# Order of the high and low products in the column units of a decoder layer

**Trace summary.** One profiled execution on the slowest core, in us unless ns is written; L12 is line 12 of the kernel. 1 busy time (PEld: TensorE's weight loads), 2 busy tenths in 40 slices (PEclk: granted clock), 3 DMA queues, 4 the chain that ended last, 5 costly groups with the idle time before them and its releaser, 6 DMA issues.

```text
span 1917.7 us, 27093 instructions
## 1 busy us (share of the span) xinstructions
PE 1893.5 (99%) x9554; PEld 1601.4 (84%) x9554; DVE 1174.1 (61%) x1351; ACT 924.2 (48%) x1074; POOL 66.8 (3%) x105
## 2 busy tenths in 40 slices
PE   8999999999999999999999999999999999999997
PEld 7888888888888888888888888888888888888885
DVE  6645555565656888875555676556545655565674
ACT  5544444545445555564444564344434443444563
POOL 1010000000000100000000000100000000000010
PEclk9999999999999999999999999999999999999999
DMA  6665555665555555555565566555555565556553
GB/s 227 206 229 180 175 175 173 209 211 196 195 190 185 202 172 186 181 175 193 186 208 196 176 200 220 196 186 189 190 193 188 183 197 190 182 180 202 177 182 125
DMA packets 99949, 364.62 MB, mean 190 GB/s; under 512 B 11544, under 2 KB 11688, under 8 KB 99464
## 3 DMA queue, kind: packets, MB, share of 16 engines
q1 hardware_dynamic: 96624, 351.32, 55.1%
q0 software_dynamic: 2960, 12.36, 2.0%
q10 hardware_dynamic: 304, 0.12, 0.0%
HBM read 361.60 MB, written 3.70 MB: 190 GB/s over the span
## 4 chain that ended last, share of the span: by engine, by line
PE 90%; DVE 5%; ACT 2%; issue 2%; DMA 1%; DVEq 0%; SPq 0%; ACTq 0%
PE ps L1402 25%; PE ps L1422 17%; PE ps L1423 17%; PE ps L1424 17%; PE ps L1404 13%; DVE w_lo L678 1%; ACT w_hi L317 1%; DVE xs L875 1%; DMA w_raw<-w_stream 1%; PE ps L1578 0%; DVE rg L986 0%; DVE x_sq L725 0%; DVE x_tok L1276 0%; DVE z L989 0%; DVE act L995 0%
## 5 line engine op out<-in xcount | busy, mean ns | idle before, releaser
L678 DVE TENSOR_TENSOR w_lo<-w_raw,w_hi 128x1024 fp32r<-128x1024 f32 x662 | 820.1, 1245 | 596.1 <-ACT w_hi L317 593.1
L317 ACT ACTIVATE w_hi<-w_raw 128x1024 fp32r<-128x1024 f32 x662 | 693.5, 1057 | 701.7 <-PE ps L1424 483.0
L1402 PE MATMUL ps<-act,w_hi 128*128 128x512 f32 x2320 | 822.3, 399 | 0.9 <-DVE act L1121 0.9
L1404 PE MATMUL ps<-act,w_lo 128*128 128x256 f32 x2320 | 649.1, 280 | 0.0
L1422 PE MATMUL ps<-w_hi,act 128*128 128x512 f32 x1344 | 525.9, 391 | 1.9 <-DVE act L1121 1.5
L1402 PEld LDWEIGHTS ps<-act,w_hi 128*128 128x128 f32 x2320 | 435.7, 188 | 107.4 <-issue 2.3
L1423 PE MATMUL ps<-w_lo,act 128*128 128x512 f32 x1344 | 524.0, 390 | 0.0
L1424 PE MATMUL ps<-w_hi,act 128*128 128x512 f32 x1344 | 523.9, 390 | 0.0
L1404 PEld LDWEIGHTS ps<-act,w_lo 128*128 128x128 f32 x2320 | 437.6, 189 | 0.5
L1422 PEld LDWEIGHTS ps<-w_hi,act 128*128 128x128 f32 x1344 | 252.9, 188 | 56.3 <-DVE w_lo L678 2.0
L1424 PEld LDWEIGHTS ps<-w_hi,act 128*128 128x128 f32 x1344 | 252.8, 188 | 52.9
(11 more groups left out here) (217 smaller groups left out, 841.5 us busy)
## 6 DMA issues: line engine op xcount, KB each, us to landing
w_raw<-w_stream SPq DMA_DIRECT2D x662, 512.0 KB, 3.3
a_rows<-decay_rows POOLq DMA_DIRECT2D x8, 512.0 KB, 5.9
x_T<-x_in SPq DMA_DIRECT2D x4, 512.0 KB, 8.2
x_tok<-x_tok_in POOLq DMA_DIRECT2D x4, 512.0 KB, 5.7
out<-x_tok SPq DMA_DIRECT2D x3, 512.0 KB, 2.8
bias<-bias_rows POOLq DMA_DIRECT2D x8, 128.0 KB, 3.9
gain_mix<-gains_in POOLq DMA_DIRECT2D x1, 1024.0 KB, 7.4
gain_mlp<-gains_in POOLq DMA_DIRECT2D x1, 1024.0 KB, 6.8
```

What stands on the lines that cost most here:

```text
L317: act.activation(whi[:, s, :], raw[:, s, :], ACT.Copy).then_inc(hi_ready, 1)
L678: dve.tensor_tensor(wlo[:, s, :], raw[:, s, :], whi[:, s, :], ALU.subtract)\
L1402: pe.matmul(out_, whi[:, s, at_:at_ + P], a.rearrange("p a t -> p (a t)"), start=first and i == 0, stop=False)
L1404: mm = pe.matmul(out_[:, T:2 * T], wlo[:, s, at_:at_ + P], a[:, 0, :], start=False, stop=last and i == len(kts) - 1)
```

**Starting point.**

- time, median of 3 runs: 1919.25 us (1919.09 to 1919.42)
- profiled execution, its time: 1919.52 us
- profiled execution, its span: 1917.7 us
- TensorE matmul (PE) busy: 1893.5 us, 99%
- TensorE weight load (PEld) busy: 1601.4 us, 84%
- VectorE (DVE) busy: 1174.1 us, 61%
- ScalarE (ACT) busy: 924.2 us, 48%
- granted TensorE clock, mean: 0.996
- chain that ended last: PE 90%, DVE 5%, ACT 2%, issue 2%, DMA 1%

**Computes.**

```python
D_MODEL = 2048; BATCH = 1; SEQ = 256; DEPTH = 1; D_FF = 4 * D_MODEL
...
h = rms_norm(x, g_mix_pre[i])
proj = jnp.einsum("bsd,de->bse", h, w_in[i])
...
merged = (g_a * jnp.einsum("bse,ed->bsd", y_attn, w_br_attn[i])
          + g_m * jnp.einsum("bse,ed->bsd", y_ssm, w_br_ssm[i])
          + g_c * jnp.einsum("bse,ed->bsd", y_sc, w_br_conv[i]))
x = x + rms_norm(jnp.einsum("bsd,de->bse", merged, w_out[i]), g_mix_post[i])
hm = rms_norm(x, g_mlp_pre[i])
u = jnp.square(jax.nn.relu(jnp.einsum("bsd,df->bsf", hm, w_mlp_up[i])))
x = x + rms_norm(jnp.einsum("bsf,fd->bsd", u, w_mlp_down[i]), g_mlp_post[i])
gate = jax.nn.sigmoid(jnp.einsum("bsd,de->bse", rms_norm(x, g_ple_pre[i]), w_ple_gate[i]))
emb = jnp.einsum("bsk,kd->bsd", p[i].astype(x.dtype), w_ple_proj[i])
x = x + rms_norm(gate * emb, g_ple_post[i])
```

**Patch.** In a column unit, for each tile of inputs, the products of the high weights of both column tiles are issued first, and then the products of the low weights of both. The order was high(0), low(0), high(1), low(1), and becomes high(0), high(1), low(0), low(1). The products, their operands, the banks and the signal after the last one are the same. In the stage `dt`, with one column tile, the order is as it was.

```diff
                 for i, kt in enumerate(kts):
                     if split is not None:
                         pe.wait_ge(turned_lo, split + kt + 1)
+                    a = act_of(kt)
                     for t in range(tiles):
                         at_ = place(i, t)
-                        out_ = bank[2 * g + t]
-                        a = act_of(kt)
-                        pe.matmul(out_, whi[:, s, at_:at_ + P], a.rearrange("p a t -> p (a t)"),
+                        pe.matmul(bank[2 * g + t], whi[:, s, at_:at_ + P], a.rearrange("p a t -> p (a t)"),
                                   start=first and i == 0, stop=False)
-                        mm = pe.matmul(out_[:, T:2 * T], wlo[:, s, at_:at_ + P], a[:, 0, :],
+                    for t in range(tiles):
+                        at_ = place(i, t)
+                        mm = pe.matmul(bank[2 * g + t][:, T:2 * T], wlo[:, s, at_:at_ + P], a[:, 0, :],
                                        start=False, stop=last and i == len(kts) - 1)
                 return mm
```

**Effect.** Run time stayed within half a per cent, down by 0.35%.

The changed kernel takes 1912.67 us (median of 7, 1911.67 to 1913.39), the kernel before 1919.18 us on the same occasions (median of 7, 1918.27 to 1920.78). The ratio is 0.9965, with a 95% interval of 0.9956 to 0.9974: faster by 0.35%, or 6.5 us. The spans of the profiled executions are 1917.7 and 1911.3 us, 6.4 us apart.

The account below looks back on a forecast made before the run. The prediction took TensorE, busy 99% at full clock, as the bound. A group of 2 x 0.227 + 2 x 0.120 = 0.693 us in either order meant no change: 1919.3 us, range 1908 to 1933 us.

Parts of the forecast that it names:

- the likeliest case: Whole kernel: time within 0.2% of the kernel before, the change being worth nothing; chance 0.54.
- TensorE bounds the kernel and nothing is removed or added: Where the change acts: TensorE busy 99% of the span at full clock; 2,304 pairs keep their weight loads and columns.
- a fixed 13 ns sits on every product, whatever its neighbours: Column units: 0.213 + 0.013 us per long product, 0.107 + 0.013 per short, so 0.693 us a group in either order.
- the 0.347 us a pair: Column units: nine pairs start within 3.12 us; less 0.227 us for a long product, 0.120 us remains for a short one.
- The fear on the slow side: Two short products in a row: each group exposes 0.068 us of load, 78 us in all, about 1998 us; slower 0.26.
- The way to faster that was named: Column units: spacing two products into the same bank saves 6 ns a pair, 14 us, about 1905 us; faster 0.2.

**Why the prediction missed the gain.**

The forecast was no change, 1919.3 us with a range of 1908 to 1933; measured were 1912.67 us, ratio 0.9965 (0.9956 to 0.9974). The time lies in the range, but the likeliest case was the wrong one.

- **The main cause of the outcome** is the succession of long products (512 columns) and short ones (256) on TensorE. Long, short, long, short runs in one of two modes, each of which lasts through a whole stretch: a group of four costs 693.3 ns in the fast mode and 706.6 ns in the slow one. Long, long, short, short costs 696.6 to 697.4 ns a group in the five longest stretches. In the second, third and fourth block of the MLP the change turned 90.44 us (slow mode) into 89.16 or 89.17 us, in the first it turned 74.96 us (fast mode) into 75.32 us. The slow mode filled more of the kernel: of the nine stretches of 100 products or more, seven with 2,432 products were slow and two with 608 fast. So the sum is a gain, 6.4 us of span.
- **That the lengths are the cause, and not the banks or the loads,** is shown by four runs. With the lengths in the new order and as many products right behind another of the same bank as before the change, the kernel took 1912.33 us. With long and short alternating, but each short product in the other bank than the long one before it, it took 1918.84 us, and with the short product in the other half of its bank 1919.02 us. With the loads in the new order and the lengths in the old one it took 1919.51 us. The kernel before took 1919.26 to 1919.28 us beside them.
- **That TensorE bounds the kernel and nothing is removed or added** was right. The counts are the same, PE is busy 99% of the span, and the gain is all in the distance between products.
- **That a fixed 13 ns sits on every product, whatever its neighbours, so that a group costs 0.693 us in either order,** is the step that failed. The fixed part is real where all products are equally long: 226.7 ns for 512 columns in the row units, and 120.0 ns for 256 columns when every high product was cut in two (1936.04 us in all, about 1937 expected). For mixed lengths it doesn't hold. Over 693.3 ns a group (twice 226.7 and twice 120.0), the old order pays 13.3 ns more in its slow mode, the new order 3.3 ns, and a kernel that regroups every second group 10 ns.
- **How the step came to look right:** the 0.347 us a pair came from nine pairs in one window of 3 us, at 1150 us. That window lies in the first MLP block, which is a fast stretch. The same reading at 1300 us gives 0.353 us a pair. Less the 0.227 us of a long product, that leaves 0.126 us for a short one, a fixed part of about 20 ns and not of 13, and the one rule for both lengths would have looked doubtful. The arithmetic was sound and the sample was one of two modes. Nor does the rule hold for the new order even there: in the first MLP block it costs 3.3 ns a group more than the old one. That the time still lies in the stated range is owed to the width of the range, not to this step.
- **The fear on the slow side,** that loads of 0.188 us can't overlap twice in a row and cost 78 us, was rightly held for the less likely case. With all products short, each with a load of its own, they came every 120.0 ns. The Trainium skill says in "TensorE: Matmul & The Clock Gate", section "Architectural detail: the array is 16× 32×32, not 1× 128×128", that a product can begin before its weight load is complete. The rows are in keeping with it: behind a short product, the next one starts 0.12 us after the start of its own load, which is recorded as 0.19 us long. They are no proof, as the start of a product in them is that of its prefetch.
- **The way to faster that was named,** 14 us from keeping two products in one bank apart, had the sign right and the reason wrong. In the new order of lengths, with two products of each group put back right behind another of the same bank, the kernel kept the whole gain (1912.33 us). So the reason that was given for faster is not the one that made it faster.

What stays open is the machinery under the modes. Nothing here shows why alternating lengths have a fast and a slow mode, or what picks one at the start of a stretch. In the traces of the four kernels with lengths alternating throughout, one trace each, the first MLP block takes 74.96 us, fast, and the second 90.44 us, slow, and the five long stretches (48 products or more) that come right behind row units are all slow. Behind attention products it is now one and now the other: the kernel before has four fast and three slow in one run of the same loop, and with the short product in the other half of its bank it is two and five. A kernel that shifts the start of a block against the products before it was not tried.

**What to carry to other kernels.**

Where TensorE is never idle, the distance between products still depends on the order of their lengths, here by 1.4% of a stretch (706.6 against 696.6 ns a group), and one order can cost 2% more in one stretch than in another (706.6 against 693.3 ns). Which bank was written and which weights were loaded made no difference to these costs. Before a per-product cost is multiplied by thousands, measure it over whole blocks in several places of the trace, first product to first product behind the block, as one short window may show only one of several modes. And a good order is not good by halves: applied to every second group, this one gave nothing (1918.87 against 1919.28 us).

**What the runs showed of the hardware.**

- Fp32r products of one length, each with a 128-column weight load of its own, cost their columns at 2.4 GHz and 13.3 ns: 226.7 ns for 512 columns (213.3 + 13.3) and 120.0 ns for 256 (106.7 + 13.3). The Trainium skill gives in "TensorE: Matmul & The Clock Gate", section "Back-to-back issue gap", N/2.4 + 2.5 ns for an isolated product, and adds that in a stream of loads and products both set the spacing. By that formula the two would be 215.8 and 109.2 ns; the measured fixed part is 13.3 ns here. No run took the loads out of the stream, so what part they have in it is not shown.
- Mixed lengths of 512 and 256 columns cost 693.3 or 706.6 ns (alternating, by the mode of the stretch), 696.6 ns (two long, two short) or 703 ns (the two orders in turn) per two long and two short ones. In the windows shown the granted clock was 1.00 and PE at no time idle.
- The cost of a mode doesn't depend on the bank, the half of the bank or the weights: the three kernels that change these had 90.44 us in the second MLP block like the kernel before. Which mode a stretch gets can differ from one round of a loop to the next: 8.40 or 8.55 us for the same 48 products.
